# Memory attention: outputs made by channel from scaled probabilities, and projections that wait chunk by chunk

**Profile.** How to read it: one execution, slowest core, us unless ns; L and a number is a source line. 1 busy time by engine, 2 the same in 40 slices (tenths; PEclk the granted TensorE clock), 3 DMA queues, 4 the chain that set the end, 5 groups by cost and what they waited for, 6 DMA issues and landing times. The chain is left out here.

```text
span 2025.0 us, 29074 instructions
## 1 busy us (share of the span) xinstructions
PE 1914.4 (95%) x11901; PEld 1450.4 (72%) x11901; DVE 758.9 (37%) x1500; ACT 651.0 (32%) x1235; POOL 543.1 (27%) x421
## 2 busy tenths in 40 slices
PE   6999889998999999998999999999989999999997
PEld 4788877777888777776887888988875444444443
DVE  4467462244322333223434244233342343343333
ACT  4542233232224444335344246343232111111110
POOL 2342233235553433159055330352200000000000
PEclk9999999999999999999999999999979999999999
DMA  5220121124124200252133220232157999999994
GB/s 158 64 87 24 43 79 56 42 63 125 32 63 126 63 22 22 63 194 73 42 123 123 63 95 24 85 101 66 42 215 296 419 406 418 421 418 418 420 420 176
DMA packets 133209, 313.40 MB, mean 155 GB/s; under 512 B 15296, under 2 KB 103120, under 8 KB 108496
## 3 DMA queue, kind: packets, MB, share of 16 engines
q1 hardware_dynamic: 133072, 311.49, 41.3%
HBM read 309.37 MB, written 2.10 MB: 154 GB/s over the span
## 5 line engine op out<-in xcount | busy, mean ns | idle before, releaser
L321 POOL TENSOR_TENSOR unit_low<-unit_ring,unit_high 128x512 fp32r<-128x512 f32 x332 | 436.7, 1341 | 719.4 <-ACT unit_high L314 719.4
L358 PE MATMUL dense<-hT,unit_high 128*128 128x512 f32 x656 | 269.7, 411 | 2.9 <-DVE dense_temps L471 1.7
L359 PE MATMUL dense<-hT,unit_high 128*128 128x512 f32 x656 | 259.2, 395 | 0.0
L360 PE MATMUL dense<-hT,unit_low 128*128 128x512 f32 x656 | 258.9, 395 | 0.0
L394 PE MATMUL dense<-unit_high,hT 128*128 128x256 f32 x832 | 242.4, 291 | 3.5 <-DVE hT L2723 3.1
L395 PE MATMUL dense<-unit_low,hT 128*128 128x256 f32 x832 | 238.0, 286 | 0.0
L396 PE MATMUL dense<-unit_high,hT 128*128 128x256 f32 x832 | 237.9, 286 | 0.0
L314 ACT CAST unit_high<-unit_ring 128x512 fp32r<-128x512 f32 x332 | 185.8, 620 | 58.7 <-PE dense L360 28.2
L394 PEld LDWEIGHTS dense<-unit_high,hT 128*128 128x128 f32 x832 | 162.4, 195 | 11.3 <-DVE hT L2723 3.5
L395 PEld LDWEIGHTS dense<-unit_low,hT 128*128 128x128 f32 x832 | 162.3, 195 | 0.6 <-issue 0.5
L396 PEld LDWEIGHTS dense<-unit_high,hT 128*128 128x128 f32 x832 | 162.2, 195 | 0.0
(11 more groups left out here) (580 smaller groups left out, 3229.3 us busy)
## 6 DMA issues: line engine op xcount, KB each, us to landing
expert_ring<-w_exp_gate SPq DMA_DIRECT2D x64, 1024.0 KB, 9.7
expert_ring<-w_exp_up SPq DMA_DIRECT2D x64, 1024.0 KB, 10.6
expert_ring<-w_exp_down SPq DMA_DIRECT2D x64, 1024.0 KB, 9.2
unit_ring<-w_in SPq DMA_DIRECT2D x55, 1024.0 KB, 5.3
unit_ring<-w_br SPq DMA_DIRECT2D x16, 512.0 KB, 6.4
unit_ring<-w_mkv SPq DMA_DIRECT2D x8, 1024.0 KB, 5.8
x<-x SPq DMA_DIRECT2D x8, 512.0 KB, 4.9
w_out_raw<-w_out SPq DMA_DIRECT2D x4, 1024.0 KB, 9.9
```

What stands on the lines that cost most here:

```text
L321: nc.gpsimd.tensor_tensor(low[:, at:at + 512], raw[:, at:at + 512], high[:, at:at + 512], ALU.subtract).then_inc(*self.split.up())
L358: nc.tensor.matmul(out, high[:, k, c], rh, start=(k == 0), stop=False)
L359: nc.tensor.matmul(out, high[:, k, c], rl, start=False, stop=False)
L360: last = nc.tensor.matmul(out, low[:, k, c], rh, start=False, stop=(k == kd - 1))
```

**Old kernel.**

| what | value |
|---|---|
| time, median of 3 (lowest to highest) | 2027.77 us (2027.35 to 2027.96) |
| the profiled execution: its time, its span | 2026.76 us, 2025.0 us |
| mean granted clock of TensorE in it | 0.974 |
| TensorE (PE) busy over the span | 1914.4 us, 95% |
| VectorE (DVE), ScalarE (ACT), GpSimd (POOL) busy | 758.9, 651.0, 543.1 us |
| 1380 to 1410 us: span and PE busy | 30.00, 30.00 us |
| 1410 to 1442.77 us: span, PE, DVE, ACT busy | 32.77, 28.20, 16.36, 15.24 us |
| 1442.77 to 1491 us (`mem_o`): span and PE busy | 48.23, 47.55 us |
| first load of expert weights | 1491.35 us |

**Task.**

```python
def memory_cross_attention(h, mem_h, w_mq, w_mkv, q_norm_w, k_norm_w, w_mo):
    q = rms_norm(split_heads(h @ w_mq, MEM_HEADS, MEM_HEAD_DIM), q_norm_w) * (MEM_HEAD_DIM ** -0.5)
    mk, mv = jnp.split(mem_h @ w_mkv, 2, axis=-1)
    k = rms_norm(split_heads(mk, MEM_HEADS, MEM_HEAD_DIM), k_norm_w)
    v = split_heads(mv, MEM_HEADS, MEM_HEAD_DIM)
    s = jnp.einsum('bhsd,bhmd->bhsm', q, k, preferred_element_type=jnp.float32)
    p = jax.nn.softmax(s, axis=-1)
    o = jnp.einsum('bhsm,bhmd->bhsd', p.astype(v.dtype), v)
    return merge_heads(o) @ w_mo
...
        x = x + parallel_mixer(rms_norm(x, norm_mix_w[l]), w_in[l], ..., w_out[l])
        x = x + memory_cross_attention(rms_norm(x, norm_mem_w[l]), rms_norm(mem, norm_memkv_w[l]), ...)
        x = x + hierarchical_moe(rms_norm(x, norm_moe_w[l]), w_group[l], w_router[l], ...)
```

**Patch.**

`turn_channels` is cut in two: the part that splits a chunk becomes `split_chunk`. In the attention ScalarE sums each row of exponentials as it makes them (`accum_out`); VectorE takes the reciprocal and scales the probabilities in place, before TensorE turns them. The turned probabilities of one head (256 by 512 tokens) are kept for two heads. The product with the values now stands in `memory_channels`: for each chunk of 128 channels, two products with the values as the stationary side and 512 tokens as the moving side, into a bank of the ring, which is split from there. The product by token, the array `y`, its transposes and the column of ones with the GpSimd memset are gone. The probabilities are turned into four banks in rotation, where there were two. In `dense_residual` only the first fill waits, before the products of each chunk, for that chunk. At the end of `block_two` the chunks of head 1 come after 13 jobs instead of 12, those of head 2 after 16 as before, and those of head 3 after the last job, which is now the 18th instead of the 20th.

```diff
-    def tokens(self, n, tiles, src, after=None):
+    def tokens(self, n, tiles, src, chunks=None):
 
         nc = self.core.nc
         self.round_rest(n)
@@ -391,11 +391,13 @@
                 for k in range(KD):
                     if t == 0:
                         pe.wait_ge(*self.ready[n, 0, k])
+                    if chunks and i == 0:
+                        pe.wait_ge(*chunks[k])
                     nc.tensor.matmul(out, src[:, 0, k, s], high[:, k, :], start=(k == 0), stop=False)
                     nc.tensor.matmul(out, src[:, 0, k, s], low[:, k, :], start=False, stop=False)
                     last = nc.tensor.matmul(out, src[:, 1, k, s], high[:, k, :], start=False, stop=(k == KD - 1))
             return last
-        return self.fill(emit, after)
+        return self.fill(emit)
...
     bank, turned, b = ring.fill(emit, after=ready)
+    ring.free[b] = split_chunk(core, S, bank, turned, dst, k)
+
+
+def split_chunk(core, S, bank, ready, dst, k):
+
+    nc = core.nc
+    section = core.section
+    high_done, low_done = core.sig("chunk_turned_high"), core.sig("chunk_turned_low")
     free = S.hT_free
 
     @section.scalar
     def _(act):
-        act.wait_ge(*turned)
+        act.wait_ge(*ready)
         act.wait_ge(*free)
         nc.scalar.copy(dst[:, 0, k, :], bank[:]).then_inc(*high_done.up())
     high = high_done.now()
@@ -2721,7 +2729,8 @@
     def _(dve):
         dve.wait_ge(*high)
         nc.vector.tensor_tensor(dst[:, 1, k, :], bank[:], dst[:, 0, k, :], ALU.subtract).then_inc(*low_done.up())
-    ring.free[b] = S.chunk["turned", k] = low_done.now()
+    S.chunk["turned", k] = low_done.now()
+    return low_done.now()
 
...
-def dense_residual(core, ring, S, name, x, after):
+def dense_residual(core, ring, S, name, x, chunks):
+
 
     nc = core.nc
     for i in range(4):
         n = ring.at[f"{name}{i}"]
         for f in range(2):
-            got = ring.tokens(n, (2 * f, 2 * f + 1), S.hT, after=after)
+            got = ring.tokens(n, (2 * f, 2 * f + 1), S.hT, chunks=chunks if i == f == 0 else None)
...
         nc.scalar.activation(pr[:, j % 3, :], c[j % 2][:, 0:N_MEM], ACT.Exp, bias=neg[:, j % 4:j % 4 + 1],
-                             scale=roots[:, j // NT, j % NT:j % NT + 1]).then_inc(*exped.up())
+                             scale=roots[:, j // NT, j % NT:j % NT + 1], accum_out=sums[:, j % 4:j % 4 + 1]).then_inc(*exped.up())
         exp_token[j] = S.bank_free[j % 2] = exped.now()
 
+    def scale(j, dve):
+        at = slice(j % 4, j % 4 + 1)
+        dve.wait_ge(*exp_token[j])
+        nc.vector.reciprocal(inv[:, at], sums[:, at]).then_inc(*scaled.up())
+        dve.wait_ge(*scaled.now())
+        nc.vector.tensor_scalar(pr[:, j % 3, :], pr[:, j % 3, :], inv[:, at], None, ALU.mult).then_inc(*scaled.up())
+        scale_token[j] = scaled.now()
+
     def turn(j, pe):
-        pe.wait_ge(*exp_token[j])
-        S.take(pe, 2 + j % 2)
+        pe.wait_ge(*scale_token[j])
+        S.take(pe, 2 + j % 4)
         for k in range(2):
-            last = nc.tensor.transpose(c[2 + j % 2][:, k * P:(k + 1) * P], pr[:, j % 3, k * P:(k + 1) * P], core.ident)
+            last = nc.tensor.transpose(c[2 + j % 4][:, k * P:(k + 1) * P], pr[:, j % 3, k * P:(k + 1) * P], core.ident)
         last.then_inc(*transposed.up())
         turn_token[j] = transposed.now()
 
     def keep(j, act):
+        h, t = j // NT, j % NT
         act.wait_ge(*turn_token[j])
-        if j >= 3:
-            act.wait_ge(*mix_token[j - 3])
-        nc.scalar.copy(prT[:, j % 3, :], c[2 + j % 2][:, 0:N_MEM]).then_inc(*turned.up())
-        keep_token[j] = S.bank_free[2 + j % 2] = turned.now()
-
-    def mix(j, pe):
-        h = j // NT
-        S.take(pe, 4 + j % 2)
-        if j % NT == 0:
-            pe.wait_ge(*S.chunk["mem_v", h])
-        if j == 0:
-            pe.wait_ge(*S.mem_ones_ready)
-        pe.wait_ge(*keep_token[j])
-        sum_of(nc, c[4 + j % 2][:, 0:W], [(prT[:, j % 3, k * P:(k + 1) * P], v[:, k, h, :]) for k in range(2)]).then_inc(*mixed.up())
-        mix_token[j] = mixed.now()
-
-    def finish(j, dve):
-        h, t = j // NT, j % NT
-        f = inv[:, j % 2:j % 2 + 1]
-        dve.wait_ge(*mix_token[j])
-        nc.vector.reciprocal(f, c[4 + j % 2][:, HD:W]).then_inc(*factored.up())
-        dve.wait_ge(*factored.now())
-        nc.vector.tensor_scalar(y[:, t, h * HD:(h + 1) * HD], c[4 + j % 2][:, 0:HD], f, None, ALU.mult).then_inc(*ended.up())
-        end_token[j] = S.bank_free[4 + j % 2] = ended.now()
-    for j in range(n + 4):
+        if h >= 2 and t == 0:
+            act.wait_ge(*S.mem_mixed[h - 2])
+        nc.scalar.copy(prT[:, h % 2, :, t * P:(t + 1) * P], c[2 + j % 4][:, 0:N_MEM].rearrange("p (k n) -> p k n", k=2)).then_inc(*turned.up())
+        S.bank_free[2 + j % 4] = S.mem_turned_in[h] = turned.now()
+    for j in range(n + 2):
         @section.tensor
         def _(pe):
             if j < n:
                 scores(j, pe)
             if 2 <= j < n + 2:
                 turn(j - 2, pe)
-            if 3 <= j < n + 3:
-                mix(j - 3, pe)
 
         @section.vector
         def _(dve):
             if j < n:
                 maximum(j, dve)
-            if j >= 4:
-                finish(j - 4, dve)
+            if 1 <= j < n + 1:
+                scale(j - 1, dve)
 
         @section.scalar
         def _(act):
@@ -3357,15 +3353,19 @@
                 exponentials(j, act)
             if 2 <= j < n + 2:
                 keep(j - 2, act)
-        if j >= 4 and (j - 4) % NT == NT - 1:
-            S.mem_heads_done[(j - 4) // NT] = end_token[j - 4]
         yield
 
 
-def memory_channels(core, ring, S, y, h):
+def memory_channels(core, ring, S, v, prT, h):
+
+    nc = core.nc
     for i in range(2):
-        k = 2 * h + i
-        turn_channels(core, ring, S, lambda t: y[:, t, k * P:(k + 1) * P], S.mem_heads_done[h], S.hT, k)
+        def emit(bank, pe):
+            pe.wait_ge(*S.chunk["mem_v", h])
+            return sum_of(nc, bank[:], [(v[:, k, h, i * P:(i + 1) * P], prT[:, h % 2, k, :]) for k in range(2)])
+        bank, mixed, b = ring.fill(emit, after=S.mem_turned_in[h])
+        ring.free[b] = split_chunk(core, S, bank, mixed, S.hT, 2 * h + i)
+    S.mem_mixed[h] = mixed
...
-    v_mem = place("mem_v", 24 * KB, [P, 2, 4, 257])
+    v_mem = place("mem_v", 24 * KB, [P, 2, 4, 256])
...
-    @section.gpsimd
-    def _(pool):
-        for token in S.attention_done + [S.chunk["turned", 7]]:
-            pool.wait_ge(*token)
-        nc.gpsimd.memset(v_mem[:, :, :, 256:257], 1.0).then_inc(*core.sig("core_pools").up())
-    S.mem_ones_ready = core.sig("core_pools").now()
-    weave(dense_residual(core, ring, S, "w_out_2_", x, mixed), sums, (1, 1, 1, 1, 1, 1))
+    weave(dense_residual(core, ring, S, "w_out_2_", x, [S.chunk["turned", k] for k in range(KD)]), sums, (1, 1, 1, 1, 1, 1))
...
-    q_mem, y = place("mem_qT", 52 * KB, [P, 8, SEQ]), place("attended", 68 * KB, [P, NT, D])
-    pr, prT = place("probs", 96 * KB, [P, 3, N_MEM]), place("probsT", 33 * KB, [P, 3, N_MEM])
-    top, neg, inv = place("max", 99 * KB, [P, 4]), place("neg_max", 99 * KB + 32, [P, 4]), place("inverse", 99 * KB + 64, [P, 2])
-    roots = place("token_norms", 99 * KB + 96, [P, 4, NT])
+    q_mem, prT = place("mem_qT", 52 * KB, [P, 8, SEQ]), place("probsT", 68 * KB, [P, 2, 2, SEQ])
+    pr = place("probs", 96 * KB, [P, 3, N_MEM])
+    top, neg, row_sums, inv = (place(n, 99 * KB + 32 * i, [P, 4]) for i, n in enumerate(("max", "neg_max", "row_sums", "inverse")))
+    roots = place("token_norms", 99 * KB + 128, [P, 4, NT])
+    S.mem_mixed, S.mem_turned_in = {}, {}
     queries = memory_queries(core, ring, S, q_mem, place("squares", 84 * KB, [P, 2, 2, SEQ]), roots)
-    jobs = memory_attention(core, ring, S, q_mem, kT_mem, v_mem, y, roots, pr, prT, top, neg, inv)
+    jobs = memory_attention(core, S, q_mem, kT_mem, roots, pr, prT, neg, row_sums, inv, top)
 
     @section.scalar
     def _(act):
...
     next(queries)
-    memory_channels(core, ring, S, y, 0)
+    channels = lambda h: memory_channels(core, ring, S, v_mem, prT, h)
+    channels(0)
     attend(2)
     next(mem_values)
-    attend(1)
-    ring.round(2)
-    memory_channels(core, ring, S, y, 1)
-    attend(2)
     ring.round(2)
     attend(2)
-    memory_channels(core, ring, S, y, 2)
+    channels(1)
+    ring.round(2)
+    attend(3)
+    ring.round(2)
+    channels(2)
     ring.round(2)
     run(jobs)
-    ring.round(2)
-    memory_channels(core, ring, S, y, 3)
-    run(dense_residual(core, ring, S, "mem_o", x, core.sig("chunk_turned_low").now()))
+    channels(3)
+    run(dense_residual(core, ring, S, "mem_o", x, [S.chunk["turned", k] for k in range(KD)]))
```

More of the change, by code:

```diff
@@ L2702, in turn_channels @@
     nc = core.nc
-    section = core.section
-    high_done, low_done = core.sig("chunk_turned_high"), core.sig("chunk_turned_low")
     def emit(bank, pe):
@@ L2744, in dense_mem_v @@
         ring.round(4)
```

(11 more changed lines are left out.)

**After the run.** Run time stayed within half a per cent, down by 0.28%.

| | median (lowest to highest), us | runs |
|---|---|---|
| before | 2025.26 (2017.31 to 2028.23) | 17 |
| after | 2019.29 (2009.53 to 2024.89) | 17 |

The ratio is 0.9972, 95% interval 0.9961 to 0.9984: faster by 5.7 us, with 3.2 to 7.9 us allowed. Runs of one kernel lie 11 to 15 us apart, about twice what the change moved them, so the spans of one pair of traces don't say where 5.7 us went. What can be compared closely is the stretch that the change touches. I cut each trace at the same four instructions: the last four transposes of the mixer (the row of `dense_temps` behind 0.8 us of idle time), the first square of a query (ScalarE), the first product of `mem_o`, and the first load of expert weights.

A forecast was written before the change was run, and what follows sets the result against it. The prediction took TensorE to bound the kernel around the change. Its terms, 3.9 + 3.1 + 1.2 - 1.7 = 6.5 us, brought 2027.8 us to 2021.3 us, in a range of 2018.0 to 2025.0 us.

The forecast's parts named there:

- What goes away is the turning of the outputs: At the attention's outputs: four groups of eight transposes, each about 0.9 to 1.07 us, together near 3.9 us, go.
- I count all 3.1 us: Before `w_out_2_` and `mem_o`: chunk-by-chunk waits remove all idle time, 1.5 us before the first and 1.61 us before the second.
- seven chunks of eight are old when the last one is being split, and 21 products cover the split: At `w_out_2_`: products of chunks already finished hide the last chunk's split, so the 1.5 us of idle time goes.
- With shorter idle time before them some of that comes back; I count 1.2 us: Both projections start at lower clock, 0.83 over 10 us and 0.77 over 4 us; 1.2 us of 2.5 to 3 returns.
- I count 1.7 us more idle time inside the attention than before.: Inside the attention: VectorE's scaling delays transposes, worst at the end with idle time near 2.5 us; 1.7 us lost in all.
- The way to the other side: VectorE's longer chain idles TensorE about 0.8 us in each of 16 jobs, 12.8 us, giving 2032.4 us; slower: chance 0.05.
- Time gained reaches the end: After the output projection: the next stage starts its own loads only then, so time gained reaches the end undiminished.

The follow-up runs named there:

- the trace with the sums behind the first chunks: The changed kernel with the first two chunks made before the last sums of squares instead of after them; ratio 0.9963 (0.9945 to 0.9981) to the kernel before.

**Why the prediction was right, and where its steps missed.**

The forecast was 6.5 us faster, from 2027.8 to 2021.3 us, in a range of 2018.0 to 2025.0 us; measured were 2019.29 us, and 5.7 us (3.2 to 7.9) against the kernel before. The direction holds, but that the sum came so near is in part luck. Its four terms, as the runs below measure them, make 3.8 + 2.7 - 1.8 - 1.4 = 3.3 us where the forecast had 3.9 + 3.1 + 1.2 - 1.7 = 6.5 us, and two traces of the touched stretch differ by 3.4 us; the interval of the whole times, 3.2 to 7.9 us, holds both. The start of 2027.8 us was the median of three runs; over seventeen the kernel before took 2025.26 us, so 6.5 us less would have been 2018.8 us.

The main cause of the gain is the idle time taken from the start of the two projections, `w_out_2_` and `mem_o`. Each kernel was traced twice; in the second traces, where the clock falls only at the end of the new attention, the stretch that the change touches, from the last transposes of the mixer to the first load of expert weights, fell by 3.4 us (219.72 to 216.33 us). With the chunk waits undone and the attention as changed it is 77.52 + 96.60 + 47.33 us, of which 2.38 us are a fall of the clock in the first part (77.52 against 75.14 us in a trace of the kernel before without one, in code that is the same), so 219.07 us. That leaves 2.7 us for the chunk waits and 0.65 us for the rework of the attention. The whole times agree: the attention alone 0.9998 (0.998 to 1.0016) of the kernel before, the chunk waits alone 0.9975 (0.9958 to 0.9992), both 0.9972 (0.9961 to 0.9984). The first two intervals overlap a little, so it is the stretches that decide.

1. **"What goes away is the turning of the outputs", 3.9 us.** Right as work: 32 transposes, four groups of eight, are gone; three took 0.90 or 0.91 us from start to start of the next row, the last 1.06 us to its own end, 3.8 us together. But little of it came out at the end, since the same rework put most of it back, as steps 3 and 4 show.

2. **"I count all 3.1 us" of idle time before the projections.** Mis-sized: 2.7 us. At `mem_o` all 1.6 us went. Its first product now begins while the last product of the attention still runs (it took 0.68 us, at a granted clock of 1.00), so the attention ends 2.05 us earlier than with the chunk waits undone and `mem_o` takes 0.33 us more, 47.66 and not 47.33: 1.7 us in all. At `w_out_2_` the argument "seven chunks of eight are old when the last one is being split, and 21 products cover the split" missed. The mixer's attention makes chunks 0 to 3 and the retention chunks 4 to 7; the last to be made is chunk 3, the fourth in the order of the sum, and only 9 products stand in front of it. The timeline of the second trace after shows them end and the rest wait:

```profile
1268.75 0.36 PE L396 MATMUL dense<-unit_high,hT 128*128 128x256 f32 x1
...
1269.78 0.28 PE L398 MATMUL dense<-unit_high,hT 128*128 128x256 f32 x1
...
1270.48 0.36 PE L396 MATMUL dense<-unit_high,hT 128*128 128x256 f32 x1 [0.42 <-DVE hT L2731]
```

 So 1.45 us of waiting became 0.42, and the stretch 1.02 us shorter (75.14 to 74.12). And the gain at `mem_o` needs the new attention: with the chunk waits put into the old kernel alone, `mem_o` still waited 0.96 us for the bank of chunk 6, because there both last chunks come out of one short row of transposes. In the new kernel no such wait is seen: the products of chunk 7 take long enough for chunk 6 to be split behind them.

3. **"With shorter idle time before them some of that comes back; I count 1.2 us" of clock.** This step failed: in the second traces the clock gave nothing back and took 1.8 us. The two slow starts seen before are not a property of that kernel: in a second trace of it, with the same waits of 1.45 and 1.61 us, both starts ran at full clock. The fall that does belong to a kernel is a new one. Behind the idle time of 1.64 + 0.51 us at the end of the attention the last eight products took 5.37 us instead of 3.60 in four traces of four, 1.8 us lost each time. With that idle time taken away by another order of the last scaling, the eight ran at full clock in the one trace taken, and the kernel reached 0.9954 (0.9936 to 0.9972) of the kernel before.

4. **"I count 1.7 us more idle time inside the attention than before."** The places were right; the idle time came out at half, though the waits cost more than it. The waits of TensorE inside the attention, in the second trace of each kernel (who waited for whom; before, then after):

```profile
PE dense L2708 <- DVE attended L3335: 1.6, 3, 0.9
...
PE core L216 <- ACT probsT L3315: 0.9, 2, 0.5
PE core L216 <- DVE attended L3335: 0.9, 1, 0.9
```

```profile
PE core L3324 <- DVE probs L3317: 3.3, 4, 1.6
...
PE dense L216 <- issue: 0.5, 1, 0.5
```

 That is 3.4 us before and 3.8 us after. The list leaves out three gaps of 0.14 us in the new attention, before the second transposes of a pair of jobs; the busy time of the attention stretch has them (stretch, us; busy us of TensorE, its weight loads, VectorE, ScalarE, GpSimd; granted clock, DMA share, GB/s; before, then after):

```profile
1345.47:1442.73 97.26, 92.27 (x517) 79.64 (x516) 30.44 (x81) 37.94 (x82) 32.87 (x26) 1.00 0.21 66
```

```profile
1342.48:1437.03 94.55, 90.33 (x454) 70.35 (x452) 28.44 (x80) 39.39 (x97) 32.87 (x26) 0.98 0.21 67
```

 TensorE is idle 4.99 us before, 1.61 of them before `mem_o`, so 3.38 us inside, and 4.22 us after: 0.8 us more and not 1.7. The old attention had its own waits, and all of them went with the divided outputs and their transposes.

 But a wait costs more than its idle time. By themselves the scores are busy 16.43 us before and 16.44 us after. Counted from the start of each to the start of what follows, idle time left out, they take 13.8 us before and 14.9 us after: ahead of a wait the end of a product overlaps nothing. The other products win 0.5 us in the same way, so the term measures 0.8 + 1.1 - 0.5 = 1.4 us.

 Counted so, 3.8 us of transposes and 1.6 us of waiting before `mem_o` are gone from the attention stretch; the waits add 1.4 us, and the products with the values 1.2 us (15.2 against 14.0 us, for the 1.8 us of clock lie in part behind the start of `mem_o`). That makes 2.8 us less, where 2.7 were measured (97.26 to 94.55 us).

5. **The way to the other side, VectorE's longer chain pacing all 16 jobs at 0.8 us each.** It didn't happen. VectorE is busy 30.44 us of 97.26 before and 28.44 of 94.55 after, and TensorE waits long for a scaling four times only: 0.49, 0.41, 0.74 and 1.64 us. What lets VectorE catch up, as I read the order of the instructions, is the query and value projections between the pairs of jobs; at the end there is nothing between. No run took them away.

6. **Time gained reaches the end.** It did: from the first expert load to the end the two second traces take 532.05 us (before) and 532.2 us (after).

Of the 5.7 us the traces place 3.4. The other 2.3 us are inside the interval, which reaches down to 3.2. A fall at the start of `w_out_2_` was seen in two of three traces without the chunk waits (1.5 and 2.4 us) and in one of five with them (0.9 us), and that would carry part of it, but eight traces are few, and this is argued and not shown.

The Trainium skill, "TensorE: Matmul & The Clock Gate", Part 1, says that the number of slow matmuls at the start of one and the same kernel varies from run to run with the phase of the hardware's observation. The traces show such a variation in the middle of a kernel: the kernel before started `mem_o` once at half clock and once at full, behind the same 1.61 us.

**What to carry to other kernels.**

When a step is made to wait piece by piece, look up which piece comes last and where it stands in the order of use, and whether the output bank is free at that time: here one late piece was the fourth of eight, and one wait was for a bank. In in-order queues, put the short operation that feeds the tail of a chain ahead of long ones that nobody waits for: moving one 0.35 us scaling (and two transposes) gained 4.1 us of a stretch, where the whole change had gained 3.4. Where runs of one kernel differ by as much as the change is worth, compare stretches between the same instructions in at least two traces of each, and don't count a clock fall that was seen once.

**What the runs showed of the hardware.**

- Behind idle time of 1.64 + 0.51 us at the end of the attention TensorE fell to half clock in four traces of four (5.37 us for eight products against 3.60; granted clock 0.50 from 1433 to 1436 us in the second trace after); idle time of 0.87 + 1.61 us before `mem_o` did so in one trace of two. A total of idle time doesn't say whether the clock falls.
- The scaling by VectorE, 128x256 in SBUF, took 0.35 us, and longer only where GpSimd was subtracting weights when it began: 0.59 to 0.62 us four times in the second trace after, and 1.00 us once in the trace with the sums behind the first chunks. What it takes is what was left of the running GpSimd instruction, and 0.15 us. In the second trace after (timeline, the two engines):

```profile
1422.79 1.27 POOL L321 TENSOR_TENSOR unit_low<-unit_ring,unit_high 128x512 fp32r<-128x512 f32 x1 [4.02 <-ACT unit_high L314]
...
1423.61 0.60 DVE L3317 TENSOR_SCALAR probs<-probs,inverse 128x256 f32<-128x256 f32 x1
...
1426.39 0.35 DVE L3317 TENSOR_SCALAR probs<-probs,inverse 128x256 f32<-128x256 f32 x1
```

  and in the trace with the sums behind the first chunks:

```profile
1419.06 1.26 POOL L321 TENSOR_TENSOR unit_low<-unit_ring,unit_high 128x512 fp32r<-128x512 f32 x1
...
1419.46 1.00 DVE L3317 TENSOR_SCALAR probs<-probs,inverse 128x256 f32<-128x256 f32 x1
```

  The GpSimd instructions end at 1424.06 and 1420.32 us, the scalings at 1424.21 and 1420.46 us. The Trainium skill, "SBUF — State Buffer", in "SBUF: two separate sides", says that GpSimd and a VectorE operation in a mode that uses two ports share a pair of ports as an exclusive lock, and that the second to come is blocked until the other's instruction is done. The traces agree: no scaling that met a GpSimd instruction ended before it, in 20 of 20 cases in five traces.
- An exponential with the sum of its row is followed by an instruction of its own on ScalarE, in the second trace after 0.19 us each:

```profile
1369.18 0.19 ACT L3308 ACTIVATION_READ_ACCUMULATOR probs<-core,neg_max,token_norms 128x1 f32 x1
```

  There are sixteen of them. ScalarE is busy 39.39 us in the attention stretch of the second trace after, against 37.94 us before. The 1.64 us wait at the end is not its doing: the last of them stands at 1426.78 us, and VectorE takes up the last scaling at 1430.87 us, behind the splits of chunks 4 and 5.
